# Latent attention: where the tiles and columns of the feed-forward norm's shift are worked off

**Profile.** The page is one execution under the profiler, slowest core; times in us unless marked ns, Lnnn a source line. Parts: engine busy times, 40 slices in busy tenths (PEclk is TensorE's granted clock), DMA queues, the critical chain, the costliest instruction groups (busy, mean ns, idle before and its releaser), DMA issues.

```text
span 2238.7 us, 31934 instructions
## 1 busy us (share of the span) xinstructions
PE 2179.1 (97%) x13251; PEld 1938.0 (87%) x13251; DVE 1415.8 (63%) x2127; ACT 966.5 (43%) x1468; POOL 158.4 (7%) x157
## 2 busy tenths in 40 slices
PE   6999999999999999999999999999999999999999
PEld 6877988888897898899898999988778889899998
DVE  6776665656577668565557666754665445666674
ACT  5545442322267555364444434434444324443443
POOL 4110000000032000000020000002002001000001
PEclk7999999999999999999999999999999999999999
DMA  7443155455421121342411332323112331133231
GB/s 265 145 143 113 58 205 188 174 203 183 163 76 57 57 88 54 105 135 73 133 57 66 123 99 91 113 85 112 52 48 82 121 113 57 67 123 105 87 111 56
DMA packets 130597, 245.51 MB, mean 110 GB/s; under 512 B 5067, under 2 KB 37286, under 8 KB 130326
## 3 DMA queue, kind: packets, MB, share of 16 engines
q1 hardware_dynamic: 125648, 228.02, 30.1%
q0 software_dynamic: 4096, 15.28, 2.0%
q10 hardware_dynamic: 710, 0.17, 0.0%
HBM read 241.36 MB, written 2.10 MB: 109 GB/s over the span
## 4 chain that ended last, share of the span: by engine, by line
PE 82%; DVE 9%; ACT 3%; DMA 2%; issue 2%; SPq 0%; POOL 0%; DVEq 0%; ACTq 0%
PE PS L66 81%; DVE t L75 5%; ACT t L72 3%; DVE t L83 2%; DVE t L86 1%; DMA t<-in_ffn_w_dram 1%; PE PS L69 1%; DMA t<-in_w_ada_dram 1%; DVE t L79 1%; SPq L101 0%; DVE t L80 0%; DMA t<-in_w_ff_dram 0%; DVE t L92 0%; POOL t L75 0%; DVE t L95 0%
## 5 line engine op out<-in xcount | busy, mean ns | idle before, releaser
L66 PE MATMUL PS<-t,t 128*128 128x256 f32 (+3 forms) x12852 | 2125.6, 328 | 27.8 <-issue 6.7
L66 PEld LDWEIGHTS PS<-t,t 128*128 128x128 f32 (+1 forms) x12852 | 1889.4, 190 | 260.2 <-issue 41.1
L72 ACT ACTIVATE t<-t 128x512 fp32r<-128x512 f32 (+9 forms) x744 | 652.8, 895 | 929.6 <-DVE t L75 461.7
L75 DVE TENSOR_TENSOR t<-t,t 128x1024 fp32r<-128x1024 f32 (+8 forms) x706 | 783.1, 1127 | 375.8 <-ACT t L72 330.5
L72 ACT ACTIVATE t<-PS 128x512 f32<-128x512 f32 (+3 forms) x335 | 178.4, 553 | 220.2 <-PE PS L66 172.6
L75 DVE TENSOR_TENSOR t<-t,PS 128x512 f32<-128x512 f32 (+2 forms) x136 | 83.5, 619 | 149.6 <-PE PS L66 140.1
L83 DVE SCALAR_TENSOR_TENSOR t<-t,t,t 128x1024 f32<-128x1024 f32 (+2 forms) x148 | 139.9, 952 | 17.3 <-DMA t<-in_w_ada_dram 11.3
L72 ACT ACTIVATE t<-t,t 128x256 f32<-128x256 f32 (+6 forms) x208 | 112.1, 549 | 84.9 <-DVE t L83 33.4
L75 POOL TENSOR_TENSOR t<-t,t 128x512 f32<-128x512 f32 (+3 forms) x65 | 68.6, 1057 | 1077.5 <-ACT t L72 920.3
L83 DVE SCALAR_TENSOR_TENSOR t<-PS,t,t 128x512 f32<-128x512 f32 (+3 forms) x128 | 82.1, 649 | 87.6 <-PE PS L66 82.1
L69 PE MATMUL PS<-t,t 128*128 128x128 f32 (+1 forms) x399 | 63.3, 303 | 27.1 <-ACT t L72 8.2
(11 more groups left out here) (33 smaller groups left out, 146.0 us busy)
## 6 DMA issues: line engine op xcount, KB each, us to landing
t<-in_w_ff_dram SPq DMA_DIRECT2D x64, 1024.0 KB, 5.1
t<-in_ffn_w_dram SPq DMA_DIRECT2D x60, 1024.0 KB, 5.0
t<-in_w_ada_dram SPq DMA_DIRECT2D x28, 1024.0 KB, 5.8
t<-in_w_ada_dram POOLq DMA_DIRECT2D x24, 512.0 KB, 4.5
t<-in_w_in_dram SPq DMA_DIRECT2D x12, 1024.0 KB, 4.9
t<-in_w_ada_dram SPq DMA_DIRECT2D x16, 512.0 KB, 11.2
t<-in_swa_w_qkv_dram SPq DMA_DIRECT2D x6, 1024.0 KB, 5.1
t<-in_ffn_w_dram SPq DMA_DIRECT2D x8, 768.0 KB, 4.4
```

The lines of the kernel that those rows point to most:

```text
L66: return Instr(self.real and self.real.matmul(o, lhs, rhs, start=start, stop=stop, **more))
L72: return Instr(self.real and self.real.activation(o, src, func, **more))
L75: return Instr(self.real and self.real.tensor_tensor(o, a, b, op))
```

**Old kernel.**

| what | before |
| --- | --- |
| median of three runs (lowest, highest) | 2239.42 us (2236.6, 2240.78) |
| profiled execution, its own time | 2240.5 us |
| its span in the profile | 2238.7 us |
| TensorE busy (PE) | 2179.1 us, 97% |
| VectorE busy (DVE) | 1415.8 us, 63% |
| ScalarE busy (ACT) | 966.5 us, 43% |
| chain that ended last | PE 82%, DVE 9%, ACT 3%, DMA 2% |
| PE, DVE, ACT busy in 190 to 240 us | 47.38, 25.38, 20.34 us of 50 |
| PE, DVE, ACT busy in 240 to 290 us | 48.64, 35.06, 24.62 us of 50 |

**Reference program.**

```python
cond = jax.nn.silu(c)
for i in range(DEPTH):
    mod = cond @ w_ada[i] + b_ada[i]
    sh1, sc1, gt1, sh2, sc2, gt2 = jnp.split(mod, 6, axis=-1)
    h = modulate(x, g_mix[i], sh1, sc1)
    y = mla(...) if i % N_MIXERS == 0 else swa(...)      # ends with o @ w_o
    x = x + gt1[:, None, :] * y
    h = modulate(x, g_mlp[i], sh2, sc2)                  # rmsnorm(x, g) * (1 + sc2) + sh2
    y = jnp.square(jax.nn.relu(h @ w_ff1[i])) @ w_ff2[i]
    x = x + gt2[:, None, :] * y
```

**Patch.** Eight single tiles leave VectorE's softmax program. Five stand now around the outputs of heads 5, 6 and 7, and three between the two halves of the output projection. The columns go from the last heads to a place after the first group of matmuls of the projection's second half, on TensorE, and on VectorE to a place behind the three tiles. GpSimd issues its eight transfers after its last rotation, not in two groups of four around it.

```diff
 def pe_mla(e):
...
             pe_m_values(e, 5)
-            pe_columns(e, 0, 3, at=0)
             pe_m_turn(e, 7)
...
 def dve_mla(e):
...
             dve_columns(e, 0, 4)
-            dve_beside(e)
             dve_m_max(e, 2)
             dve_split(e, WX["uq"][3])
             dve_m_soft(e, 2)
             dve_m_out(e, 0)
-            dve_beside(e)
             dve_m_max(e, 3)
-            dve_beside(e)
             dve_uq(e, 3, WX["uq"][3])
             dve_m_out(e, 1)
             dve_m_max(e, 4)
-            dve_beside(e)
             dve_m_max(e, 5)
             dve_m_soft(e, 3)
-            dve_beside(e)
             dve_m_max(e, 6)
-            dve_beside(e)
             dve_m_soft(e, 4)
             dve_m_max(e, 7)
-            dve_beside(e)
             dve_m_soft(e, 5)
             dve_m_out(e, 2)
-            dve_beside(e)
             dve_split(e, WX["mo"][0])
             dve_m_soft(e, 6)
             dve_m_out(e, 3)
             dve_m_soft(e, 7)
             dve_m_out(e, 4)
-            dve_columns(e, 0, 3)
             dve_split(e, WX["mo"][1])
+            dve_beside(e, 2)
             dve_m_out(e, 5)
+            dve_beside(e)
             dve_m_out(e, 6)
+            dve_beside(e)
             dve_m_out(e, 7)
+            dve_beside(e)
             td.hand([(acc, ("mv", 7))])
 
         def pool_mla(e):
             pool_rotate(e, ("qr", 2), F, COS)
-            pool_beside(e, 4)
             pool_rotate(e, ("qr", 3), F, COS)
-            pool_beside(e, 4)
+            pool_beside(e, 8)
...
         def pe_mo(e):
             pe_linear(e, ("mo", 0), WX["mo"][0:2], FOUR, o_of, x_until("mo", 0))
-            pe_linear(e, ("mo", 1), WX["mo"][2:4], FOUR, o_of, x_until("mo", 4), halves=True, mid=pe_close(e, n_ff0))
+            pe_linear(e, ("mo", 1), WX["mo"][2:4], FOUR, o_of, x_until("mo", 4), halves=True,
+                      mid={(0, 0, 0): lambda: pe_columns(e, 0, 3), **pe_close(e, n_ff0)})
...
         def dve_mo(e):
             x0 = lambda j, h: (x_init, j)
             dve_resid(e, "mo", n_ff0, ("mo", 0), 0, WX["mo"][0:2], mo_scale, x0, [(mod, (0, 2))])
+            dve_beside(e, 3)
+            dve_columns(e, 0, 3)
             dve_resid(e, "mo", n_ff0, ("mo", 1), 4, WX["mo"][2:4], mo_scale, x0, halves=True)
```

**Effect.** The kernel now needs 0.58% more time.

The changed kernel takes 2251.78 us (median of 4 runs, 2249.07 to 2253.32) against 2238.95 us for the kernel before in the same comparison: 12.8 us longer, a ratio of 1.0058 with a 95% interval of 1.0046 to 1.007. The profiled execution spans 2251.2 us.

A forecast was written before the change was run, and what follows sets the result against it. TensorE was taken to bound the kernel, also where the change acts. The terms +6.3 - 0.5 = +5.8 us on 2239.4 gave about 2245.5 us, with a range of 2241.5 to 2249.5.

The forecast's parts named there:

- The wait for the columns: Output projection, second half: TensorE waits 6.3 us, from 230.7 to 237.0, for the last tile's transfer and sum.
- The softmaxes and the two tiles: Last heads: softmaxes give back at most 3.25 us, two tiles cost some 2.5 us of VectorE; net gain about 0.5 us.
- The clock: TensorE behind its waits: no term in the forecast, which counted only the waits' own length.
- The columns cost about the same in either place: Last heads against output projection: the sixteen column records cost the same in either place, so no term in the sum.

The follow-up runs named there:

- both new orders: Changed kernel with the output part of head 5 ahead of the two tiles and the last three tiles ahead of the first residual: 2240.58 us.

**Why the prediction was wrong.**

It forecast slower, and the direction and the main wait were right, but 12.8 us were lost where 6.1 were forecast (2245.5 on 2239.4; the sum that it gave, +5.8, makes 2245.2). The main cause of the loss is that TensorE, which sets the end of this kernel, now waits twice in the middle of dense work, 3.05 us ahead of the values of the last head (head 7) and 6.85 us ahead of the columns (the small matmuls that sum the shift's tiles over the partitions), and that each wait is followed by matmuls at about half of the full clock, 4.9 us more. With both waits cut to about 1 us by another order on VectorE the kernel took 2240.58 us, against 2251.78 with the change and 2238.92 before. With TensorE released as late as in the change, but its waits filled with 29 useless matmuls, it took 2245.69. The step that failed is the price of a wait: the prediction counted its length alone and put the slow matmuls behind it at nothing.

| step, in the traces | us |
| --- | --- |
| from the turning of head 0 to that of head 1, 9.18 where it was 8.08: a low clock behind a wait that both kernels have, longer in this one execution | +1.10 |
| softmaxes shorter: from the turning of head 1 to that of head 6 40.71, before 43.51 | -2.80 |
| wait ahead of the values of head 7, for its PSUM bank behind two tiles | +3.05 |
| values of head 7 at a clock of 0.59 | +1.70 |
| columns: 1.71 gone from the old place, about 1.9 in the new | +0.2 |
| wait ahead of the columns, for the last tile | +6.85 |
| columns and the matmuls behind them at 0.50 to 0.52 | +3.18 |
| sum; the traces differ by 13.46 at that point, the medians by 12.83 | +13.28 |

- **The wait for the columns: right.** The prediction said that the sum is complete only when the last tile's transfer, which can start only once the tile two places earlier is consumed, has landed and been added, and that TensorE waits 6.3 us. It waited 6.85. The transfer took 3.94 us where 3.8 was assumed, and 0.28 us lay ahead of its issue. Placing the three tiles ahead of the first residuals removed this wait and brought the time to 2241.25 us.
- **The softmaxes and the two tiles: mis-sized, with the wrong sign.** The prediction set a gain of the softmaxes of at best some 3 us against the two tiles that now stand ahead of the output part of head 5, some 2.5 us of VectorE, and came to -0.5 us. The gain was 2.80 us, but TensorE's wait there was 3.05: +0.25 us before any clock. With the output part put ahead of the two tiles alone the wait was 0.98 us and the kernel took 2248.54 us, so the tiles account for 2.07 us. The 0.98 us were not in the sum. Since the columns had left, TensorE came 1.71 us sooner after the turning of head 6 to the place, and VectorE only 0.61 (the output part started 8.08 us after that turning in the kernel before, 7.47 with it ahead of the tiles). The tile at 192.16 was also not directly in front of the turning at 196.19, as the prediction read it: a split of 2.28 us stood between them.
- **The clock: left out, the step that failed.** The prediction counted a wait as its own length. In the changed kernel the granted clock was 0.59 in the 4.15 us behind the first wait and 0.50 in the 3.56 us of the columns, and it returned to 1.00 within 4.2 and about 7 us. The matmuls lost 1.70 and 3.18 us by it, most of the 6.7 us that the forecast missed. The kernel before shows 1.00 in all these places, but not everywhere: behind its wait of 2.45 us at 144.60 the clock was 0.80 on the mean of 8.08 us, a row from which a price could have been estimated (0.2 of 8.08, about 1.6 us). The Trainium skill says in "TensorE: Matmul & The Clock Gate", section Part 1: The HAM clock gate, that a gate lets TensorE run at 1.2 GHz when it has been idle and at 2.4 GHz when busy; the trace agrees, with 0.50 and 1.00 as the two levels.
- **Idleness, and not the transfers, lowered the clock: shown.** The values of head 7 and the matmuls behind the columns were slow beside transfers at about 400 GB/s, the columns beside 198. With the waits filled the first two ran beside 402 and 383 GB/s at 1.00, the values in 2.29 us, and the columns took 1.9 us instead of 3.56. With the last three tiles placed early, and so no wait ahead of the columns, these ran at 1.00 beside 387 GB/s. And behind the wait ahead of the turning of head 0 the clock of the changed kernel was low beside no transfer at all (0.69 at 0 GB/s). The kernel with the filled waits became 6.1 us faster by doing more.
- **The columns cost about the same in either place: right at the full clock.** Their removal shortened the old place by 1.71 us (5.52 between the turnings of heads 6 and 7 before, 3.81 after), and they took about 1.9 us in the new place with the waits filled.

**What to carry to other kernels.**

Work that is taken out of a busy queue has to land where its consumer comes well behind it; look for what now stands directly ahead of something TensorE waits for, and follow a two-buffer chain back to when its last transfer can be issued. Where TensorE is dense, price a wait of some microseconds at more than its length: here 9.9 us of waiting brought 4.9 us of slow matmuls. The price is not fixed by the wait: behind the same wait of 3.05 us the low clock cost 1.70 us in one trace and about 2.8 us (an estimate, half of 5.57 us at 0.50) in another. Look in the trace of the kernel at hand for a wait that is followed by a low clock, and take the price from there. An earlier arrival at a queue that is late itself is no gain; it turns into a longer wait: of the 1.71 us that TensorE came sooner to the last head, 0.98 became a wait even with the tiles out of the way.

**What the runs showed of the hardware that was not expected.**

A short wait was followed by a low clock in one place and not in another, in the one profiled execution of each kernel. A wait of 0.98 us ahead of the values of head 7 left the granted clock at 1.00. A wait of 1.06 us ahead of the columns, which are matmuls of a single column, in the kernel with both new orders, was followed by 1.00 in the columns themselves and then, with TensorE busy all the time, by 0.61 and 0.50 from 229 us on, for about 3 us. With no wait ahead of them the same columns left the clock at 1.00, and so they did behind a wait of 0.92 us where 26 extra matmuls of 512 columns ran before it. Which part the wait and which the columns have in this, no run here separates.
